# Other banks for the scan parts, and another way to add the last blocks, in the last five steps of a hybrid decoder step

## The chip, the core and the metric

The kernel runs on one core of a Trainium2 chip. The metric is the device time of one execution in microseconds (us), the median of several runs. TensorE (PE in the rows) multiplies matrices and writes its results to PSUM, which has 8 banks of 128 x 512 floats here; VectorE (DVE), ScalarE (ACT) and GpSimd (POOL) do elementwise work; SyncE (SP) issues DMAs, and so does GpSimd. Each engine works through a stream of its own in order, and engines wait for each other by semaphores.

## The reference

Two layers run over 16 meta tokens with 1024 prompt tokens, and over 8 sample tokens, with the same weights. Layer 0 is gated linear attention (GLA), layer 1 a Mamba-2 state-space mixer (SSD). Only the end of layer 1 matters here:

```python
def ssd_chunk_step(S, inp):
    x, dt, a, Bm, Cm = inp
    ...
    y = jnp.einsum('bijg,bijgr,bjgrp->bigrp', cb, lmat * dt[:, None], x)
    y = y + jnp.einsum('bign,bgrpn->bigrp', Cm, S) * jnp.exp(acum)[..., None]
    ...
    S = jnp.exp(a_last)[..., None, None] * S + jnp.einsum('bjgn,bjgr,bjgrp->bgrpn', Bm, w, x)
    return S, y
...
    y = y + d_skip.astype(f32).reshape(SSD_GROUPS, SSD_HPG)[..., None] * x
    y = y.reshape(bsz, l, SSD_DINNER) * jax.nn.silu(z)
    yg = y.reshape(bsz, l, SSD_GROUPS, SSD_DINNER // SSD_GROUPS)
    yg = yg * lax.rsqrt(jnp.mean(yg * yg, axis=-1, keepdims=True) + NORM_EPS)
    y = yg.reshape(bsz, l, SSD_DINNER) * w_norm.astype(f32)
    out = y.astype(h.dtype) @ w_out
...
        x = x + rmsnorm(y, post_norm[i]).astype(x.dtype)
```

So per block of tokens: the scan gives an own part (within the block) and a part from the state; skip term, gate by z, norm over a group of 512 channels, output projection, a norm over the 1024 columns of the sum over groups, and the addition to the residual stream.

## The kernel before

The tokens are cut into 9 blocks: block 0 holds 8 sample rows and 16 meta rows, blocks 1 to 8 hold 128 prompt tokens each. Blocks 0 to 4 are group 0, blocks 5 to 8 group 1. The channels are cut into 4 units. An event is a unit and a block; this text writes "step 3.6" for unit 3, block 6, and steps 2.8, 3.5, 3.6, 3.7 and 3.8 are the last five. All matrix products run in pieces of 4 bytes split into a high and a low part.

TensorE does two things in turn: the input projections ("pieces", `Pieces`, banks 0 to 2), which fill every gap until they are done, and the scan steps of `Ssd`. The order of all work is one list, made by `Plan.skeleton`; every engine walks through it and takes its own tasks. When step 2.8 begins the pieces are finished, so from there on only the steps are left. In a late step the tasks come in this order: decays of the next step (ScalarE), scan (L2499, L2502, L2509), gates (transposes of z, L2588), loads, inputs of the next step (L2359 to L2361), products of the step before, turn (transposes of the gated output, L2621), square, and for unit 3 the tasks r_square, r_add, r_out that end a block one or two steps back.

The banks of the scan: `X` (bank 3) takes the inputs, `M` (bank 4) B turned and C B, `Y[0]` and `Y[1]` (banks 5 and 6) the own part and the part from the state, `SU` (bank 7) the new state part and, up to step 2.8, also the transposed z and the turned output. `Y[0]` and `Y[1]` are also where `pe_products` (L2640, matmuls at L848: 24 of them, two halves of 512 columns) builds the output projection. `banks_free` makes a scan wait until VectorE has added the products before it (`added`), and `pe_products` waits until VectorE has summed all scan parts issued so far (`y_summed`, L2546). In steps 3.5 to 3.8 the transposed z goes to bank 0 and the turned output to bank 1, which the pieces have left.

VectorE per step: skip term (L2523), state decay and new state (L2531, L2534), part from the state (L2538), own part (L2542), sum (L2546), gate (L2602), inputs of the next step (L2387 to L2401), the addition of the products times the row's root into `y_acc` (L2145, two halves), the low part of the turned output (L2639). Weights are split by ScalarE (L872) and VectorE (L881); two of the last unit's four weights can't be split before products 2.8 are done, since they share their place.

The end of a block: ScalarE sums squares (L1035), GpSimd takes the root in three instructions (L1047, L1050, L1053), VectorE scales the rows by root and norm weight (L1071). Blocks 0 to 4 are then added to the stream in DRAM by a DMA of GpSimd's with addition (`accumulate`, L1004). Blocks 5 to 8 are treated otherwise (`added_here`): SP loads the stream's rows into `last_rows` (L990), VectorE adds (L1077), SP stores (L1009).

## Time and profile before

| | us |
|---|---|
| median of 3 runs | 1531.34 (1528.44 to 1532.91) |
| profiled execution | 1527.04 |
| its span, first to last instruction | 1525.3 |
| TensorE busy | 1422.1 (93%) |
| VectorE busy | 1170.3 (77%) |
| ScalarE busy | 837.6 (55%) |
| GpSimd busy | 241.8 (16%) |
| mean granted TensorE clock | 0.982 |

The page's row of 40 slices shows TensorE at 9 tenths or more nearly everywhere, and at 8 and 5 in the last two slices (38 us each). Time counts from the span's start. A row of the timeline gives start, duration, engine, line, operation, output and inputs, count, and in brackets how long the engine was idle before it and what released it. Starts are exact to about 0.1 us, the ends of matmuls are modelled; a pair of neighbouring starts tells more than a duration. An idle engine costs only where the chain that ends last goes through it.

### The profile page before, as it was taken

The page shows a single profiled execution, that of the slowest core. Times are in us where ns is not written, and L with a number is a line of the kernel's source. Part 1 is how long each engine was busy: PE and PEld are TensorE (multiplying, and loading weights), DVE is VectorE, ACT ScalarE, POOL GpSimd, SP SyncE. Part 2 cuts the span into 40 slices and gives each one's busy share as a digit, 9 for nine tenths or more (in the row PEclk, how much of TensorE's full clock was granted, in tenths as well). Part 3 has the DMA queues.
Part 4 walks back from the last instruction along what each step waited for, and adds up shares of the span by engine and source line. Part 5 has one row for each costly group of instructions (what it writes and reads, how often), then busy time and mean ns, then how long its engine had stood idle before and what let it go on. Part 6 is the DMA issues. An engine that isn't in the chain of part 4 may idle for free. (4 is left out here: it accounts for less than half of the span.)

```text
span 1525.3 us, 31313 instructions
## 1 busy us (share of the span) xinstructions
PE 1422.1 (93%) x11554; PEld 1181.4 (77%) x11554; DVE 1170.3 (77%) x2592; ACT 837.6 (55%) x1877; POOL 241.8 (16%) x421
## 2 busy tenths in 40 slices
PE   6999998799999969999999999989999999999985
PEld 5989887667888759898888988867777777777754
DVE  4566687767777987968886998976879787687775
ACT  4745555365656545546565754654666474655451
POOL 5010122011422100011120220220012110000012
PEclk9999999999999989999999999999999999999998
DMA  7474556255576343458844855742675665555541
GB/s 201 129 222 127 184 174 219 79 170 166 156 200 191 105 129 96 139 125 222 250 119 134 275 149 157 226 128 78 195 226 150 179 180 151 173 153 156 174 139 62
DMA packets 284162, 247.34 MB, mean 162 GB/s; under 512 B 32696, under 2 KB 250908, under 8 KB 283340
## 3 DMA queue, kind: packets, MB, share of 16 engines
q1 hardware_dynamic: 274348, 212.51, 47.0%
q0 software_dynamic: 9664, 32.84, 7.9%
q8 instruction: 93, 1.52, 0.4%
q14 instruction: 57, 0.47, 0.1%
HBM read 184.59 MB, written 65.00 MB: 164 GB/s over the span
## 5 line engine op out<-in xcount | busy, mean ns | idle before, releaser
L1452 PE MATMUL bank<-h,w 128*128 128x268 f32 (+1 forms) x4752 | 834.7, 330 | 23.1 <-ACT w L863 16.2
L1452 PEld LDWEIGHTS bank<-h,w 128*128 128x128 f32 x4752 | 701.0, 191 | 100.9 <-issue 24.7
L879 DVE TENSOR_TENSOR w<-w_raw,w 128x1024 fp32r<-128x1024 f32 x132 | 160.9, 1219 | 38.0 <-ACT w L863 37.6
L848 PE MATMUL bank<-s_w_out,s_yt_hi 128*128 128x512 f32 (+2 forms) x544 | 169.8, 402 | 3.8 <-DVE s_ys L2546 3.8
L863 ACT ACTIVATE w<-w_raw 128x1024 fp32r<-128x1024 f32 x132 | 138.7, 1051 | 7.9 <-DMA w_raw<-in_ssd_w_in_dram 7.7
L1530 DVE SCALAR_TENSOR_TENSOR conv<-before_conv,cw,conv 128x260 f32<-128x260 f32 (+2 forms) x216 | 125.3, 580 | 4.2
L848 PEld LDWEIGHTS bank<-s_w_out,s_yt_hi 128*128 128x128 f32 (+2 forms) x544 | 97.0, 182 | 30.8 <-issue 4.4
L848 PE MATMUL bank<-g_w_out,g_ot_hi 128*128 128x512 f32 (+2 forms) x288 | 97.5, 427 | 1.5 <-DVE g_ot_lo L2088 1.3
L848 PE MATMUL bank<-s_w_out,s_yt_lo 128*128 128x512 f32 x240 | 95.6, 398 | 0.0
L2630 ACT ACTIVATE s_yt_hi<-bank 128x512 fp32r<-128x512 f32 (+1 forms) x36 | 20.1, 558 | 124.7 <-PE bank L2621 124.6
L2333 ACT ACTIVATE s_decay<-s_decay,t_ac 128x128 f32<-128x128 f32 (+1 forms) x288 | 85.5, 379 | 1.2
L1498 ACT ACTIVATE conv<-bank,cw 128x268 f32<-128x268 f32 (+1 forms) x72 | 45.9, 637 | 71.6 <-PE bank L1452 55.0
L2308 POOL TENSOR_SCALAR s_ymean<-s_ysum 128x1 f32<-128x1 f32 (+1 forms) x36 | 18.4, 512 | 380.7 <-ACT squares L2611 380.5
L1783 POOL TENSOR_SCALAR g_omean<-g_osum 128x1 f32<-128x1 f32 (+1 forms) x36 | 16.8, 466 | 387.1 <-ACT squares L2060 387.0
L2291 POOL DMA_DIRECT2D out_dram<-s_sample_state x32 | 25.1, 784 | 302.9 <-DVE s_sample_state L2445 302.9
L1602 DVE SCALAR_TENSOR_TENSOR stage<-stage,conv 128x268 f32<-128x268 f32 (+1 forms) x72 | 37.3, 518 | 40.5 <-ACT stage L1559 40.2
L848 PEld LDWEIGHTS bank<-g_w_out,g_ot_hi 128*128 128x128 f32 (+2 forms) x288 | 53.2, 188 | 19.2 <-DVE g_ot_lo L2088 3.1
L1821 ACT ACTIVATE g_decays<-g_decays 128x1024 f32<-128x1024 f32 (+1 forms) x36 | 35.2, 978 | 57.1 <-DVE g_decays L1809 57.1
L2145 DVE SCALAR_TENSOR_TENSOR y_acc<-bank,s_yrstd,y_acc 128x512 f32<-128x512 f32 (+1 forms) x54 | 39.5, 745 | 34.6 <-PE bank L848 34.3
L1871 ACT ACTIVATE g_vr_turned<-bank 128x512 f32<-128x512 f32 (+1 forms) x36 | 21.3, 591 | 74.0 <-PE bank L1859 74.0
L1490 ACT ACTIVATE conv<-bank 128x268 f32<-128x268 f32 (+1 forms) x72 | 32.7, 454 | 40.5 <-PE bank L1452 36.2
L2509 PEld LDWEIGHTS bank<-s_xdt,s_decay 128*32 128x32 f32 (+1 forms) x2112 | 33.7, 109 | 27.3 <-issue 27.3
(258 smaller groups left out, 2465.5 us busy)
## 6 DMA issues: line engine op xcount, KB each, us to landing
w_raw<-in_ssd_w_in_dram SPq DMA_DIRECT2D x80, 512.0 KB, 4.3
w_raw<-in_gla_w_in_dram SPq DMA_DIRECT2D x48, 512.0 KB, 4.5
s_decay<-kept_acd SPq DMA_DIRECT2D x32, 512.0 KB, 6.4
w_raw<-in_ssd_w_out_dram SPq DMA_DIRECT2D x30, 512.0 KB, 4.0
g_chunk<-kept_gq SPq DMA_DIRECT2D x32, 448.0 KB, 5.1
s_chunk<-kept_sq SPq DMA_DIRECT2D x32, 384.0 KB, 4.8
kept_sq<-stage SPq DMA_DIRECT2D x80, 134.0 KB, 4.4
kept_sq<-stage SPq DMA_DIRECT2D x40, 256.0 KB, 4.9
```

The source lines that it names most:

```text
L848: last = pe.matmul(bank[0:r, :], yt[a][:, k, 0:r], wo[:, b, 512 * half:512 * half + 512], start=(k + a + b == 0), stop=(k == tiles - 1 and ...
L863: act.activation(self.part(i, 0), self.raw(i), ACT.Copy).then_inc(self.w_hi, 1)
L879: dve.tensor_tensor(self.part(i, 1), self.raw(i), hi, ALU.subtract).then_inc(self.w_lo, 1)
L1452: last = pe.matmul(bank[:, 0:n], w[:, p.tile % 2, a, k, :], h[:, b, k, c:c + n], start=(i == 0), stop=(i == len(terms) - 1))
L1490: act.activation(self.work(i)[:, 0:n], bank[:, 0:n], ACT.Tanh, scale=0.5).then_inc(self.tanhed, 1)
L1498: act.activation(self.work(i)[:, 0:n], bank[:, 0:n], ACT.Identity, scale=m["cw"][:, 3, a:a + 1], bias=m["cw"][:, 4, a:a + 1])
L1530: return dve.scalar_tensor_tensor(out=u[:, off:n], in0=x[:, k:k + w], scalar=cw[:, k, a:a + 1], in1=u[:, off:n], op0=ALU.mult, op1=ALU.add)
L1602: dve.scalar_tensor_tensor(out=self.slot(i)[:, 0:n], in0=self.slot(i)[:, 0:n], scalar=1.0, in1=self.work(i)[:, 0:n], op0=ALU.add, op1=ALU. ...
L1821: act.activation(E, E, ACT.Abs).then_inc(self.dabs, 1)
L2145: return dve.scalar_tensor_tensor(out=y, in0=bank, scalar=rstd, in1=y, op0=ALU.mult, op1=ALU.add)
L2333: last = act.activation(L[0:n, r, :], L[0:n, r, :], ACT.Relu, scale=-1.0, bias=ac[0:n, s, h:h + 1])
L2509: last = pe.matmul(self.Y[0][rows, r * HD:(r + 1) * HD], G[0:n, r, rows], t["xdt"][0:n, r * HD:(r + 1) * HD], start=True, stop=True)
```

## The change

In steps 2.8 and 3.5 to 3.8 (`LATE`):

- The scan's own part goes to bank 0 and the part from the state to bank 2; the transposed z and the turned output share bank 1. For step 2.8 both leave `SU`.
- The scan no longer waits for the products' addition, but for the pieces' banks, `y_summed` and `s_new` of the step before, and in step 2.8 for the turned output of step 2.7. The transposes of z wait for L2639 of the step before.
- The products wait for the previous products' addition and for the states kept so far, no longer for the sum of the scan just issued.

Blocks 5, 6 and 7 are added by GpSimd's DMA like blocks 0 to 4. Only block 8 stays in SBUF: VectorE multiplies its rows by the norm weight in two halves while the squares and the root are made (`weigh`), then multiplies each half by the root and adds the stream's rows in one instruction (`add_last`); SP stores the halves apart. At the end of the list, r_add of block 7 moves ahead of products 3.8.

```diff
-        end = [(1, ("products", 0)), (1, ("r_add", -1)), (1, ("r_out", -1)), (1, ("r_in", 0)), (1, ("r_square", 0)),
+        end = [(1, ("r_add", -1)), (1, ("products", 0)), (1, ("r_out", -1)), (1, ("r_in", 0)), (1, ("r_square", 0)),
                (1, ("r_add", 0)), (1, ("r_out", 0))]
...
     def added_here(self, L, s):
-        return (L, group_of(s)) == (1, 1)
+        return (L, s) == (1, STEPS - 1)
...
+    def weigh(self, dve, L, s):
+
+        row, o = self.m["y"][:, s, :], oev(U - 1, s)
+        self.h_free(dve)
+        for half in range(2):
+            cols = slice(512 * half, 512 * half + 512)
+            dve.wait_ge(self.added_to[L], 2 * o + half + 1)
+            dve.tensor_tensor(self.weighed_rows()[:, cols], row[:, cols], self.m["pw"][:, cols],
+                              ALU.mult).then_inc(self.r_scaled, 1)
+
+    def add_last(self, dve, L, s):
+
+        job, x = ("r", L, s), self.place()
+        dve.wait_ge(self.rooted, self.jobs[job] + 1)
+        dve.wait_ge(self.r_scaled, self.adds[(L, s)] + 1)
+        dve.wait_ge(self.r_in, 16)
+        for half in range(2):
+            cols = slice(512 * half, 512 * half + 512)
+            dve.scalar_tensor_tensor(out=x[:, cols], in0=self.weighed_rows()[:, cols], scalar=self.rstd(job),
+                                     in1=x[:, cols], op0=ALU.mult, op1=ALU.add).then_inc(self.r_added, 1)
...
+    def last_banks_free(self, pe, u, s):
+
+        e = ev(u, s)
+        self.pieces.all_free(pe)
+        if (u, s) == self.LATE[0]:
+            pe.wait_ge(self.yt_lo, self.issued[("scan", u, s)]["turn"])
+        pe.wait_ge(self.y_summed, e)
+        pe.wait_ge(self.s_new, e)
+
+    LATE = [(U - 2, STEPS - 1)] + [(U - 1, s) for s in GROUP_STEPS[1]]
...
+    def own(self, u, s):
+        return self.pieces.banks[0] if self.late(u, s) else self.Y[0]
+
+    def from_state(self, u, s):
+        return self.pieces.banks[2] if self.late(u, s) else self.Y[1]
...
     def z_bank(self, u, s):
 
-        return self.pieces.banks[0] if self.last_unit(u, s) else self.SU
+        return self.pieces.banks[1] if self.late(u, s) else self.SU
...
-            if self.last_unit(u, s):
-                self.pieces.all_free(pe)
+            if self.late(u, s):
                 pe.wait_ge(self.gated, e)
+                if (u, s) != self.LATE[0]:
+                    pe.wait_ge(self.yt_lo, oev(u, s))
...
     def pe_products(self, pe, u, s):
         pe.wait_ge(self.yt_lo, oev(u, s) + 1)
-        pe.wait_ge(self.y_summed, self.issued[("products", u, s)]["scan"])
+        scans = self.issued[("products", u, s)]["scan"]
+        if scans > ev(*self.LATE[0]):
+            pe.wait_ge(self.y_summed, ev(*self.LATE[0]))
+            pe.wait_ge(self.s_kept, U - 1 if self.late(u, s) else U - 2)
+            pe.wait_ge(self.added, 2 * oev(u, s))
+        else:
+            pe.wait_ge(self.y_summed, scans)
```

TensorE, step 3.6, from its scan to the first of products 3.5 (bank numbers are those of the text; `s_added`: products added; `s_y_summed`: scan parts summed; `s_yt_lo`: L2639 done). Before:

```order
L2499 MATMUL bank6<-states,s_chunk 128x512 [waits s_y_summed,s_s_new,s_yt_lo,s_added]
L2502 MATMUL bank7<-s_xw,s_b_turned 128x512 [waits s_b_turned,s_xw_ready]
L2509 MATMUL bank5<-s_xdt,s_decay 32x64 [waits s_attn]
L2588 MATMUL bank0<-ident,s_z 128x128 [waits piece_free2,piece_free1,s_gated,piece_free0,s_z_in0]
L2359 MATMUL bank3<-ident,s_chunk 128x128 [waits s_answered,s_cb_masked,s_gated,s_skipped,s_ck_in1]
L848 MATMUL bank5<-w,s_yt_hi 128x512 [waits s_y_summed,s_yt_lo]
```

And with the change:

```order
L2553 MATMUL bank2<-states,s_chunk 128x512 [waits s_y_summed,piece_free2,s_s_new,piece_free1,piece_free0]
L2556 MATMUL bank7<-s_xw,s_b_turned 128x512 [waits s_b_turned,s_xw_ready]
L2563 MATMUL bank0<-s_xdt,s_decay 32x64 [waits s_attn]
L2643 MATMUL bank1<-ident,s_z 128x128 [waits s_yt_lo,s_gated,s_z_in0]
L2389 MATMUL bank3<-ident,s_chunk 128x128 [waits s_answered,s_cb_masked,s_gated,s_skipped,s_ck_in1]
L852 MATMUL bank5<-w,s_yt_hi 128x512 [waits s_s_kept,s_added,s_y_summed,s_yt_lo]
```

The instructions stand in the same places; the scan has left banks 5 and 6, and the first product waits no longer for the sum of this step's scan.

VectorE, from the gate of step 3.8 to the end of its stream. Before:

```order
L2602 TENSOR_TENSOR s_ys<-s_ys,bank0 128x512 [waits s_z_turned,s_y_summed]
L2145 SCALAR_TENSOR_TENSOR y_acc<-bank5,s_yrstd,y_acc 128x512 [waits s_out_done,s_rooted]
L2145 SCALAR_TENSOR_TENSOR y_acc<-bank6,s_yrstd,y_acc 128x512 [waits s_out_done]
L2639 TENSOR_TENSOR s_yt_lo<-bank1,s_yt_hi 128x512 [waits s_yt_hi]
L1071 SCALAR_TENSOR_TENSOR y_acc<-y_acc,stats,norm_weight 128x1024 [waits row_rooted,row_pw_in]
L1077 TENSOR_TENSOR last_rows<-last_rows,y_acc 128x1024 [waits r_in,row_r_scaled]
L2145 SCALAR_TENSOR_TENSOR y_acc<-bank5,s_yrstd,y_acc 128x512 [waits s_out_done,s_rooted]
L2145 SCALAR_TENSOR_TENSOR y_acc<-bank6,s_yrstd,y_acc 128x512 [waits s_out_done]
L1071 SCALAR_TENSOR_TENSOR y_acc<-y_acc,stats,norm_weight 128x1024 [waits row_rooted,row_pw_in]
L1077 TENSOR_TENSOR last_rows<-last_rows,y_acc 128x1024 [waits r_in,row_r_scaled]
L1071 SCALAR_TENSOR_TENSOR y_acc<-y_acc,stats,norm_weight 128x1024 [waits row_rooted,row_pw_in]
L1077 TENSOR_TENSOR last_rows<-last_rows,y_acc 128x1024 [waits r_in,row_r_scaled]
```

And with the change:

```order
L2657 TENSOR_TENSOR s_ys<-s_ys,bank1 128x512 [waits s_z_turned,s_y_summed]
L2175 SCALAR_TENSOR_TENSOR y_acc<-bank5,s_yrstd,y_acc 128x512 [waits s_out_done,s_rooted]
L2175 SCALAR_TENSOR_TENSOR y_acc<-bank6,s_yrstd,y_acc 128x512 [waits s_out_done]
L2691 TENSOR_TENSOR s_yt_lo<-bank1,s_yt_hi 128x512 [waits s_yt_hi]
L1106 SCALAR_TENSOR_TENSOR y_acc<-y_acc,stats,norm_weight 128x1024 [waits row_rooted,row_pw_in] x2
L2175 SCALAR_TENSOR_TENSOR y_acc<-bank5,s_yrstd,y_acc 128x512 [waits s_out_done,s_rooted]
L2175 SCALAR_TENSOR_TENSOR y_acc<-bank6,s_yrstd,y_acc 128x512 [waits s_out_done]
L1088 TENSOR_TENSOR last_rows<-y_acc,norm_weight 128x512 [waits s_added,piece_done]
L1088 TENSOR_TENSOR last_rows<-y_acc,norm_weight 128x512 [waits s_added]
L1099 SCALAR_TENSOR_TENSOR last_rows<-last_rows,stats 128x512 [waits r_in,row_r_scaled,row_rooted]
L1099 SCALAR_TENSOR_TENSOR last_rows<-last_rows,stats 128x512
```

The additions into `last_rows` of blocks 6 and 7 are gone (that of block 5, too, ahead of these rows), the scaling of block 7 stands before the last addition of products, and block 8 ends in four halves.

GpSimd, from the root of block 6 on. Before:

```order
L1047 TENSOR_TENSOR stats<-stats 128x1 [waits row_squared]
L1053 TENSOR_TENSOR stats<-stats,power 128x1 [waits row_meant]
L2308 TENSOR_SCALAR s_ymean<-s_ysum 128x1 [waits s_added,row_squared]
L2311 TENSOR_TENSOR s_yrstd<-s_ymean,power 128x1 [waits s_meant]
L1047 TENSOR_TENSOR stats<-stats 128x1 [waits row_squared]
L1053 TENSOR_TENSOR stats<-stats,power 128x1 [waits row_meant]
L2316 DMA out_3_dram<-s_sample_state 128x4x128 [waits s_s_kept]
L1047 TENSOR_TENSOR stats<-stats 128x1 [waits row_squared]
L1053 TENSOR_TENSOR stats<-stats,power 128x1 [waits row_meant]
```

And with the change:

```order
L1061 TENSOR_TENSOR stats<-stats 128x1 [waits row_squared]
L1067 TENSOR_TENSOR stats<-stats,power 128x1 [waits row_meant]
L1016 DMA out_0_dram<-y_acc 128x1024 [waits x1_out1,row_r_scaled]
L2338 TENSOR_SCALAR s_ymean<-s_ysum 128x1 [waits s_added,row_squared]
L2341 TENSOR_TENSOR s_yrstd<-s_ymean,power 128x1 [waits s_meant]
L1061 TENSOR_TENSOR stats<-stats 128x1 [waits row_squared]
L1067 TENSOR_TENSOR stats<-stats,power 128x1 [waits row_meant]
L1016 DMA out_0_dram<-y_acc 128x1024 [waits x1_out0,row_r_scaled]
L2346 DMA out_3_dram<-s_sample_state 128x4x128 [waits s_s_kept]
L1016 DMA out_0_dram<-y_acc 128x1024 [waits x1_out1,row_r_scaled]
L1061 TENSOR_TENSOR stats<-stats 128x1 [waits row_squared]
L1067 TENSOR_TENSOR stats<-stats,power 128x1 [waits row_meant]
```

The transfer of block 5 stands between the root of block 6 and that of the outputs of step 3.8, those of blocks 6 and 7 on both sides of the state's transfer.

## Rows read from the trace of the kernel before

**Rows 1.** Busy time by window: window, length, then each engine busy, its clock, DMA share.

```profile
1300.00:1400.00 100.00, 100.00 (x751) 78.20 (x750) 78.16 (x118) 53.21 (x117) 5.64 (x10) 1.00 0.52 155
...
1460.00:1480.00 20.00, 15.88 (x125) 11.61 (x124) 13.63 (x19) 7.94 (x20) 0.74 (x2) 0.91 0.48 166
```

**Rows 2.** Timeline, TensorE, late steps: start, us, line, tiles, count, idle before and releaser.

```profile
1437.80 1.10 PE L2499 MATMUL bank<-states,s_chunk 128*128 128x512 f32 x2 [1.46 <-issue]
...
1441.76 0.39 PE L2361 MATMUL bank<-s_chunk 128*128 128x128 f32 x2
1443.15 0.70 PE L848 MATMUL bank<-s_w_out,s_yt_hi 128*128 128x512 f32 x2 [1.00 <-DVE s_ys L2546]
...
1449.92 0.63 PE L2693 MATMUL bank<-ident,states 128*128 128x128 f32 x4 [0.50 <-DVE y_acc L2145]
1451.66 1.10 PE L2499 MATMUL bank<-states,s_chunk 128*128 128x512 f32 x2 [1.12 <-issue]
...
1457.08 0.70 PE L848 MATMUL bank<-s_w_out,s_yt_hi 128*128 128x512 f32 x2 [1.07 <-DVE s_ys L2546]
...
1468.29 0.63 PE L2359 MATMUL bank<-ident,s_chunk 128*128 128x128 f32 x4 [0.96 <-issue]
...
1471.60 0.70 PE L848 MATMUL bank<-w,s_yt_hi 128*128 128x512 f32 x2 [2.35 <-issue]
...
1478.80 0.60 PE L2621 MATMUL bank<-ident,s_ys 128*128 128x128 f32 x4
...
1484.90 0.70 PE L848 MATMUL bank<-w,s_yt_hi 128*128 128x512 f32 x2 [0.72 <-DVE s_ys L2546]
...
1490.56 0.60 PE L2621 MATMUL bank<-ident,s_ys 128*128 128x128 f32 x4
...
1499.03 0.70 PE L848 MATMUL bank<-w,s_yt_hi 128*128 128x512 f32 x2 [3.86 <-DVE s_ys L2546]
...
1506.23 0.60 PE L2621 MATMUL bank<-ident,s_ys 128*128 128x128 f32 x4
...
1508.24 0.74 PE L848 MATMUL bank<-w,s_yt_hi 128*128 128x512 f32 x2 [0.98 <-DVE s_yt_lo L2639]
```

**Rows 3.** Timeline, VectorE, steps 3.6 to 3.8 and the tail.

```profile
1467.51 0.68 DVE L2523 TENSOR_TENSOR s_ys<-bank,t_dskip 128x512 f32<-128x512 f32 x1
...
1480.74 0.69 DVE L2523 TENSOR_TENSOR s_ys<-bank,t_dskip 128x512 f32<-128x512 f32 x1
...
1498.92 0.69 DVE L2602 TENSOR_TENSOR s_ys<-s_ys,bank 128x512 f32<-128x512 f32 x1
...
1514.14 0.75 DVE L2145 SCALAR_TENSOR_TENSOR y_acc<-bank,s_yrstd,y_acc 128x512 f32<-128x512 f32 x1 [1.98 <-PE bank L848]
...
1516.12 1.22 DVE L1077 TENSOR_TENSOR last_rows<-last_rows,y_acc 128x1024 f32<-128x1024 f32 x1
1518.15 1.28 DVE L1071 SCALAR_TENSOR_TENSOR y_acc<-y_acc,stats,norm_weight 128x1024 f32<-128x1024 f32 x1 [0.80 <-POOL stats L1053]
1519.46 1.23 DVE L1077 TENSOR_TENSOR last_rows<-last_rows,y_acc 128x1024 f32<-128x1024 f32 x1
```

**Rows 4.** Timeline, TensorE, products 3.5 across the clock's rise.

```profile
1474.69 1.05 PE L848 MATMUL bank<-s_w_out,s_yt_hi 128*128 128x512 f32 x2
...
1475.97 0.67 PE L848 MATMUL bank<-w,s_yt_hi 128*128 128x512 f32 x2
```

**Rows 5.** Timeline, GpSimd, the roots.

```profile
1482.62 0.19 POOL L1050 TENSOR_SCALAR stats<-stats 128x1 f32<-128x1 f32 x1
...
1511.57 0.55 POOL L1053 TENSOR_TENSOR stats<-stats,power 128x1 f32<-128x1 f32 x1
...
1516.23 1.17 POOL L1050 TENSOR_SCALAR stats<-stats 128x1 f32<-128x1 f32 x1
```

**Rows 6.** Nine transfers of L1004, issue to landing; GpSimd's queue in 440 to 450.

```profile
DMA to landing us min/median/max: 5.4/6.5/7.8
...
q0 software_dynamic: 144, 0.52, 34.0%
```

More of the change, by code:

```diff
@@ L651, in _ @@
                 rows.scale(dve, *at)
+            elif name == "r_square" and rows.added_here(*at):
+                rows.weigh(dve, *at)
+            elif name == "r_add" and rows.added_here(*at):
+                rows.add_last(dve, *at)
             elif name == "r_add":
@@ L2178, in __init__ @@
                     count["gates0"] += 1
-                elif name in count and not (name == "turn" and self.last_unit(u, s)):
+                elif name in count and not (name == "turn" and self.late(u, s)):
                     count[name] += 1
@@ L2508, in pe_scan @@
                 rows = slice(j, min(j + SUB, n))
-                last = pe.matmul(self.Y[0][rows, r * HD:(r + 1) * HD], G[0:n, r, rows],
+                last = pe.matmul(self.own(u, s)[rows, r * HD:(r + 1) * HD], G[0:n, r, rows],
                                  t["xdt"][0:n, r * HD:(r + 1) * HD], start=True, stop=True)
@@ L2558, in z_bank @@
     def z_bank(self, u, s):
-        return self.pieces.banks[0] if self.last_unit(u, s) else self.SU
+        return self.pieces.banks[1] if self.late(u, s) else self.SU
     def y_bank(self, u, s):
-        return self.pieces.banks[1] if self.last_unit(u, s) else self.SU
+        return self.pieces.banks[1] if self.late(u, s) else self.SU
     def pe_gates(self, pe, u, s):
```

52 lines of the change are left out of this document (29 added, 23 removed).

## The prediction

> **What bounds the kernel now.** I read the busy time by windows first. Up to 1400 us TensorE is never idle and its granted clock is 1.00; from 1460 to 1480 it works 15.88 of 20 us and its clock is 0.91 [rows 1]. So only the last steps have room, and the change touches only them. The timeline of TensorE says where the room is. I write "step 3.6" for unit 3, block 6. In each late step TensorE issues the scan matmuls of the step, the transposes of z, the inputs of the next step, then the 24 products of the step before (L848), then the turn (L2621). The products always stand behind a gap: 1.00 us at 1443.15, released by VectorE's L2546, the last sum of the scan; 2.35 at 1471.60; 3.86 at 1499.03 [rows 2]. The reason is in the code: L2499 and L2509 write the two banks in which the products are built, so products of step s-1 must wait until VectorE has read the scan parts of step s, and the next scan must wait until VectorE has added the products (a gap of 1.12 before the scan at 1451.66) [rows 2]. TensorE and VectorE take turns instead of overlapping. After the last products comes a serial tail on ScalarE, GpSimd, VectorE and one store.
>
> **The scan parts in other banks.** The order on each engine stays; waits go. I shift the landmarks of the timeline, one by one.
>
> Step 2.8. The scan starts at 1437.80 as before: it still waits for the turned outputs of step 2.7, whose bank (SU) it writes. The last two input matmuls start at 1441.76 and take 0.22, so products 2.7 start at 1441.98 instead of 1443.15: **1.2 us** [rows 2]. From scan to products the stream then takes 4.18 (1437.80 to 1441.98), the length that I use for every step with inputs.
>
> Step 3.5. The state transposes (1449.92) wait for the addition of products 2.7, move by 1.2 to 1448.75 and take 0.44. The scan then follows at 1449.2 instead of 1451.66, where it waited for L2639 of VectorE behind a weight conversion. Products 2.8 start 4.18 later, at 1453.4 instead of 1457.08: **3.7 us** in all [rows 2]. The new wait of the z transposes for L2639 costs nothing: at 1506.23 all that lies between a turn and the end of L2639 took under 2.0, so that after the turn at 1447.6, and with a weight conversion of 1.3 between, it ends by 1451; they come at 1452.1.
>
> Step 3.6. Here VectorE leads. Weights 2 and 3 of the last unit can be scaled only after products 2.8, and VectorE reaches the skip term, L2523, at 1467.51 [rows 3], 4.8 us after products 2.8 ended (1457.08 + 5.66); the inputs of step 3.7 wait for it (1468.29). All of that moves with products 2.8, by 3.7: L2523 runs from 1463.8 to 1464.5, the inputs end at 1465.4, and products 3.5 start there instead of at 1471.60: **6.2 us** in all. TensorE still idles here, about 1.6 us.
>
> The clock. Products 3.5 took 7.20 us (1471.60 to 1478.80) and products 3.7 took 7.20 (1499.03 to 1506.23), products 3.6 only 5.66 (1484.90 to 1490.56) [rows 2]. In the slow ones two matmuls take 1.05 us, the 1.2 GHz level, against 0.67 when it is over [rows 4]. They came behind the longest idle spells, 0.96 and 2.35 within 4.3 us, and 3.86. The longest spell left is 1.6, and before the change spells of 1.46 and 1.12 were followed by full speed. I take 5.66 for both, which gives 1.5 each: the turn of step 3.6 comes at 1471.1 instead of 1478.80, **7.7 us** in all.
>
> Step 3.7. Turn 0.45, then 4.18: products 3.6 start 4.6 after the turn, at 1475.7, instead of 6.1 after it (1484.90): **9.2 us** in all. VectorE's L2523 starts 1.9 after the turn [rows 3], before the inputs need it.
>
> Step 3.8 has no inputs. Scan, z and 0.45 of turn take 3.9, so products 3.7 start at 1485.3 instead of 1499.03, and with the clock full the turn of step 3.8 comes at 1491.0 instead of 1506.23: **15.2 us** in all. Check on VectorE: its gate L2602 ended 9.05 after the turn (1490.56 to 1499.61) [rows 2, 3], now 1.2 earlier, since one of the additions of L1077 is gone; the products end at 9.6. TensorE is the later one, narrowly. Products 3.8 follow 2.0 after the turn as before, through ScalarE and L2639.
>
> **Blocks 5, 6 and 7 added by GpSimd's transfers.** Three loads and three stores on SP's queue and three L1077 of 1.22 us on VectorE go. GpSimd gets three issues. In its queue the transfer of block 5 stands before the roots of step 3.8, the others before the root of block 8. Block 5's is issued at about 1485, and GpSimd is next needed near 1493, block 7's at 1497.5 against 1500.6: a slack of 8 and of 3 us covers them. The scaling of block 7 (L1071) now stands on VectorE before the additions of products 3.8; it waits for the root of block 7, which by the old distance of 5.9 us from the turn (1506.23 to 1512.12) [rows 5] comes at 1496.9, and by my working at 1496 to 1497, as one L1077 no longer holds GpSimd up. It ends by 1498.2, the second half of products 3.8 by 1499.0. The first half is added late, the second on time: nothing, or 0.5 at worst. Transfers of block 6 and 7 are issued at about 1496 and 1497.5; landing took 5.4 to 7.8 [rows 6], thus by 1505.3 at the latest if they don't queue.
>
> **The tail.** I count from VectorE's last addition, 1514.14, to the end, 1525.3: 11.2 us. Before, the root released VectorE 4.0 after it [rows 3]. The second took 1.17 because VectorE ran L1077 beside it (1516.12 to 1517.34); alone it takes 0.19 [rows 3, 5]. Then came 1.28 and 1.23 on VectorE, and 4.6 for the store and the end. Now VectorE weighs the two halves at 0.75 to 2.1 beside the squares. GpSimd wants to start at 1.6, gets through at about 2.2 and has the root at 3.1. Two halves of about 0.68 (half of 1.28) end at 4.5; with 4.6 behind it the end is at 9.1, 2.0 less. Against this, each accumulating transfer takes some 3.4 us of all 16 DMA engines (34.0% of 10 us for 0.52 MB) [rows 6]. Two of them started near 1497.5 are busy until about 1505, and the final stores, issued at 1502.8 and 1503.5, share the engines with them. I charge 0.7, between 0 and 1.5. Tail: **1.3 us**, between 0.5 and 2.0.
>
> The Trainium skill (SBUF, State Buffer, section Who interferes with whom) says that a VectorE instruction with two SBUF inputs and a GpSimd instruction that reads SBUF exclude each other. The trace agrees: L1050 took 1.17 beside one and 0.19 away from it [rows 5]. By that rule the new weighing can hold the last root up; that is the wait to 2.2 above.
>
> **Sum.** 15.2 + 1.3 = 16.5 us, with bounds 13 and 18.5. The profiled execution took 1527.04 (span 1525.3 and 1.74 around it), 4.3 below the median of 1531.34; it would come to 1510.5, and the median to 1531.34 - 16.5 = **1514.8**.
>
> **Rivals.**
>
> Clock still falling. The idle spells near 1463 and 1492 remain, and the clock goes down after them: 3.1 us stay lost, 1517.9. For it: four of five late gaps remain in some form. Against: gaps of this size were harmless before. The Trainium skill (TensorE: Matmul & The Clock Gate, A second HAM failure mode: psum-queue depth-cycling) speaks against the change here: frequent short idles between groups of matmuls are enough to make the clock swing. By it both losses stay.
>
> The transfers end last. If block 7's accumulation runs only after block 6's (landing 7.8 after 1496.0, then 7.8 more), it lands at 1511.6, against the last store at 1506.2: 5.4 more, 1520.2. For it: every transfer of this sort is on one queue, and SP's last wait includes them. Against: in the trace they landed in 5.4 to 7.8 while loads filled the engines; here little else runs.
>
> The next wait takes its place. VectorE is busy 13.63 of 20 us from 1460 to 1480 [rows 1], some 9.5 in a step of 14. If each of steps 3.5 to 3.8 loses 1.5 us to a VectorE or ScalarE result that I took to be early, 6 us of the gain are lost: 1520.8. For it: at step 3.8 the margin is under 2 us, and ScalarE's decays of the next step end late. Against: TensorE's own work is 10.3 a step (0.45 + 4.18 + 5.66), the longer.
>
> No freeing at all: the products start where they did and the tail alone gains, 1530. It would need a bank that is still shared; the order of instructions shows none.
>
> Slower than before. The clock stays at 1.2 GHz through the late blocks. At that level three matmuls take 1.28 (1474.69 to 1475.97) [rows 4], so a block of 24 takes about 10.2 instead of 5.66, 4.6 more; six blocks cost 27.5, and the time is 1542.3. It decides from 16.5 / 4.6 = 3.6 blocks on. Against it: with TensorE fuller than this the clock was 1.00 for a hundred microseconds [rows 1].
>
> **How the numbers follow.** Forecast 0.60 (its own range 1512 to 1518), clock 0.15, transfers 0.08, next wait 0.11, no freeing 0.04, slower 0.02. The predicted time is the forecast's, 1514.8. The range takes in the clock, transfers and next wait above, and the gain's upper bound with the runs' spread of some 2 us below: 1510.5 to 1521.5. Faster by over 0.3% (4.6 us, about what a measurement of this kernel can tell from no change) 0.94, within 0.3% 0.04, slower 0.02.
>
> **What would show it.** In the profile after, the gaps before L848's successors should be gone except one of about 1.6 us before the inputs of step 3.7 and the last one before products 3.8; products should start about 1441.9, 1453.4, 1465.4, 1475.7, 1485.3 and 1493; all six blocks should take 5.7; VectorE's last instruction should end near 1503.5 and the span be near 1509. If a granted clock below 1 stands in 1460 to 1490, the clock's term was wrong; if the last thing to land is GpSimd's, the tail's; if a gap moved to scans, waiting for xw or decay, the turn-taking only changed places.

## The result and the profile after

The changed kernel takes 1511.26 us, the median of 4 runs (1509.14 to 1515.21); the kernel before took 1532.12 beside it (1528.44 to 1533.45). The measured ratio is 0.9886, with a 95% interval from 0.9866 to 0.9905; the quotient of these two medians alone would be 0.9864, or 20.9 us less. The forecast was 1514.8, with a range from 1510.5 to 1521.5. The profiled execution took 1509.73, with a span of 1508.0: 17.3 us less than the 1525.3 before, where 16.5 were forecast. Two executions of the experiments below were far slower than the others of their kernel (3511.9 us, and 1602.62 us at a granted clock of 0.838) and are left out of the medians given there.

Windows of the kernel after, core 0 (columns as in [rows 1]):

```profile
1300.00:1400.00 100.00, 100.00 (x751) 78.22 (x750) 78.26 (x118) 53.27 (x117) 6.66 (x10) 1.00 0.51 155
...
1440.00:1460.00 20.00, 19.50 (x216) 15.36 (x213) 18.75 (x28) 10.62 (x25) 1.62 (x3) 1.00 0.59 190
1460.00:1480.00 20.00, 18.41 (x206) 13.79 (x205) 18.40 (x28) 13.41 (x38) 2.46 (x7) 1.00 0.21 61
1480.00:1500.00 20.00, 17.37 (x138) 12.97 (x136) 15.92 (x22) 7.24 (x19) 8.33 (x15) 1.00 0.34 53
```

From 1300 to 1400 nothing changed. From 1460 to 1480 TensorE works 18.41 us instead of 15.88 and VectorE 18.40 instead of 13.63 [rows 1], in the same 20 us: the two overlap now. The granted clock is 1.00 there instead of 0.91.

Timeline of TensorE, kernel after; L852 are the products (before: L848), L2673 the turn (L2621), L2752 the state transposes (L2693), L2389 the inputs (L2359), L2553 the scan (L2499), L2643 the transposes of z. It answers to [rows 2]:

```profile
1437.99 1.10 PE L2553 MATMUL bank<-states,s_chunk 128*128 128x512 f32 x2 [1.72 <-DVE s_yt_lo L2691]
...
1441.95 0.39 PE L2391 MATMUL bank<-s_chunk 128*128 128x128 f32 x2
1442.10 0.71 PE L852 MATMUL bank<-s_w_out,s_yt_hi 128*128 128x512 f32 x2
...
1448.85 0.63 PE L2752 MATMUL bank<-ident,states 128*128 128x128 f32 x4 [0.50 <-DVE y_acc L2175]
1449.31 1.02 PE L2553 MATMUL bank<-states,s_chunk 128*128 128x512 f32 x2
...
1453.37 0.71 PE L852 MATMUL bank<-s_w_out,s_yt_hi 128*128 128x512 f32 x2
...
1462.56 0.63 PE L2643 MATMUL bank<-ident,s_z 128*128 128x128 f32 x4 [0.19 <-DVE s_yt_lo L2691]
1464.59 0.63 PE L2389 MATMUL bank<-ident,s_chunk 128*128 128x128 f32 x4 [1.40 <-issue]
...
1465.30 0.71 PE L852 MATMUL bank<-w,s_yt_hi 128*128 128x512 f32 x2
...
1470.97 0.60 PE L2673 MATMUL bank<-ident,s_ys 128*128 128x128 f32 x4
...
1475.43 0.71 PE L852 MATMUL bank<-w,s_yt_hi 128*128 128x512 f32 x2
...
1481.10 0.60 PE L2673 MATMUL bank<-ident,s_ys 128*128 128x128 f32 x4
...
1484.79 0.72 PE L852 MATMUL bank<-w,s_yt_hi 128*128 128x512 f32 x2
...
1490.48 0.60 PE L2673 MATMUL bank<-ident,s_ys 128*128 128x128 f32 x4
...
1492.49 0.73 PE L852 MATMUL bank<-w,s_yt_hi 128*128 128x512 f32 x2 [0.97 <-DVE s_yt_lo L2691]
```

A row without a bracket means that the engine came straight from the work before. Five of six blocks of products now start so. In [rows 2] all of these starts had a wait in front of them. A block takes about 5.67 wherever it stands (1465.30 to 1470.97, 1475.43 to 1481.10).

| start of | before | forecast | after | gain forecast | gain measured |
|---|---|---|---|---|---|
| products 2.7 | 1443.15 | 1442.0 | 1442.10 | 1.2 | 1.05 |
| products 2.8 | 1457.08 | 1453.4 | 1453.37 | 3.7 | 3.71 |
| products 3.5 | 1471.60 | 1465.4 | 1465.30 | 6.2 | 6.30 |
| turn 3.6 | 1478.80 | 1471.1 | 1470.97 | 7.7 | 7.83 |
| products 3.6 | 1484.90 | 1475.7 | 1475.43 | 9.2 | 9.47 |
| products 3.7 | 1499.03 | 1485.3 | 1484.79 | 13.7 | 14.24 |
| products 3.8 | 1508.24 | 1493.0 | 1492.49 | 15.2 | 15.75 |
| end of the span | 1525.3 | 1508.8 | 1508.0 | 16.5 | 17.3 |

VectorE at the end, kernel after (L2175 was L2145, L1106 was L1071, L2657 was L2602); it answers to [rows 3]:

```profile
1488.55 0.69 DVE L2657 TENSOR_TENSOR s_ys<-s_ys,bank 128x512 f32<-128x512 f32 x1
...
1495.49 1.28 DVE L1106 SCALAR_TENSOR_TENSOR y_acc<-y_acc,stats,norm_weight 128x1024 f32<-128x1024 f32 x1 [1.86 <-POOL stats L1067]
1496.69 0.75 DVE L2175 SCALAR_TENSOR_TENSOR y_acc<-bank,s_yrstd,y_acc 128x512 f32<-128x512 f32 x1
1498.38 0.75 DVE L2175 SCALAR_TENSOR_TENSOR y_acc<-bank,s_yrstd,y_acc 128x512 f32<-128x512 f32 x1 [0.94 <-PE bank L852]
1499.05 1.28 DVE L1088 TENSOR_TENSOR last_rows<-y_acc,norm_weight 128x512 f32<-128x512 f32 x2
1501.34 1.41 DVE L1099 SCALAR_TENSOR_TENSOR last_rows<-last_rows,stats 128x512 f32<-128x512 f32 x2 [1.00 <-POOL stats L1067]
```

GpSimd in the same place (L1061 and L1064 were L1047 and L1050); it answers to [rows 5]:

```profile
1497.07 0.92 POOL L1016 DMA_DIRECT2D out_dram<-y_acc  x1
1499.97 0.41 POOL L1061 TENSOR_TENSOR stats<-stats 128x1 f32<-128x1 f32 x1 [1.98 <-ACT squares L1049]
1500.47 0.19 POOL L1064 TENSOR_SCALAR stats<-stats 128x1 f32<-128x1 f32 x1
```

Time from issue to landing in the kernel after, first GpSimd's three accumulating transfers (512 KB each, L1016, answering to [rows 6]), then SP's two final stores (256 KB each, L1023):

```profile
DMA to landing us min/median/max: 5.4/5.6/7.6
```

```profile
DMA to landing us min/median/max: 2.9/3.1/3.2
```

From the last addition (1498.38) to the end are 9.62 us, 11.16 before. Block 7's transfer is issued at 1497.07 and lands after 7.6, at 1504.7. The second store is issued at 1502.8 and lands last.

### The profile page after: what moved, and what is told of

Same layout as the page of the kernel before. It is cut to its first block and busy times, and to the rows that moved or that the text cites. A ratio compares the mean times of both kernels' runs of the same rounds, so it can differ in the third digit from the quotient of the medians.

```text
span 1508.0 us, 31302 instructions
## 1 busy us (share of the span) xinstructions
PE 1416.8 (94%) x11554; PEld 1179.1 (78%) x11554; DVE 1166.0 (77%) x2591; ACT 837.3 (56%) x1877; POOL 241.6 (16%) x424
## 5 line engine op out<-in xcount | busy, mean ns | idle before, releaser
L852 PE MATMUL bank<-s_w_out,s_yt_hi 128*128 128x512 f32 (+2 forms) x544 | 168.1, 398 | 2.0 <-DVE s_ys L2600 1.7
L852 PEld LDWEIGHTS bank<-s_w_out,s_yt_hi 128*128 128x128 f32 (+2 forms) x544 | 95.9, 180 | 28.4 <-issue 2.5
L852 PE MATMUL bank<-g_w_out,g_ot_hi 128*128 128x512 f32 (+2 forms) x288 | 97.2, 426 | 1.1 <-DVE g_ot_lo L2118 0.9
L852 PE MATMUL bank<-s_w_out,s_yt_lo 128*128 128x512 f32 x240 | 94.7, 395 | 0.0
L852 PEld LDWEIGHTS bank<-g_w_out,g_ot_hi 128*128 128x128 f32 (+2 forms) x288 | 52.9, 186 | 18.9 <-DVE g_ot_lo L2118 2.9
L2175 DVE SCALAR_TENSOR_TENSOR y_acc<-bank,s_yrstd,y_acc 128x512 f32<-128x512 f32 (+1 forms) x54 | 39.2, 745 | 19.1 <-PE bank L852 19.0
```

What stands on the lines that cost most here:

```text
L852: last = pe.matmul(bank[0:r, :], yt[a][:, k, 0:r], wo[:, b, 512 * half:512 * half + 512], start=(k + a + b == 0), stop=(k == tiles - 1 and ...
L2175: return dve.scalar_tensor_tensor(out=y, in0=bank, scalar=rstd, in1=y, op0=ALU.mult, op1=ALU.add)
```

## The experiments

**How they are compared.** The turn of step 2.7 lies ahead of all that the change touches. It came at 1435.74 in the kernel before, at 1435.66 in the kernel after, and between 1434.9 and 1443.8 in the experiments. So I read three numbers from the trace of one execution of each kernel: D, the distance from turn 2.7 to the start of products 3.8; E, from there to the end of the span; and T, from VectorE's last addition (L2175 or L2145) to the end. Before: D 72.50, E 17.06, T 11.16. After: D 56.83, E 15.51, T 9.62.

**The theory** is that of the prediction: the banks give all that is gained in the steps, the clock's 1.5 us a block among it, because the idle spells shrink; the transfers and the weighing give the tail. **Rivals**: the transfers free VectorE enough to give part of the steps' gain; the clock would have recovered anyway; the last transfer sets the end.

### The banks alone

The kernel before with the edits to banks and waits, the additions and stores of blocks 5 to 8 left as they were. The core of it:

```diff
+    def own(self, u, s):
+        return self.pieces.banks[0] if self.late(u, s) else self.Y[0]
+    def from_state(self, u, s):
+        return self.pieces.banks[2] if self.late(u, s) else self.Y[1]
...
-        pe.wait_ge(self.y_summed, self.issued[("products", u, s)]["scan"])
+        scans = self.issued[("products", u, s)]["scan"]
+        if scans > ev(*self.LATE[0]):
+            pe.wait_ge(self.y_summed, ev(*self.LATE[0]))
...
```

> The banks alone: the kernel before with the late steps' scan parts, z and turned outputs in the banks of the projections and the waits that go with it; blocks 5 to 8 are still loaded, added by VectorE and stored by SP. Theory (the end of turn-taking between scan and products is the gain): products 3.8 start within 0.5 us of where they do in the changed kernel (1492.5), 15.7 us earlier than before, and the tail is the old one of 11.2 us from VectorE's last L2145 to the end; span about 1503.7 to 1504 less nothing, that is 1498.4 + 11.2 = 1509.6, median about 1516. Rival (the three loads, VectorE additions and stores that went away freed the late steps): products 3.8 start near 1505 and no more than 4 us are gained.

Measured: 1515.12 us, ratio 0.9904 (0.9887 to 0.9921); D 56.97, E 17.07, T 11.17. Two of TensorE's gaps, the one before scan 2.8 and the one before products 3.8, and then VectorE's last addition:

```profile
1442.58 1.10 PE L2523 MATMUL bank<-states,s_chunk 128*128 128x512 f32 x2 [1.72 <-DVE s_yt_lo L2661]
...
1497.23 0.73 PE L848 MATMUL bank<-w,s_yt_hi 128*128 128x512 f32 x2 [0.98 <-DVE s_yt_lo L2661]
```

```profile
1503.13 0.75 DVE L2145 SCALAR_TENSOR_TENSOR y_acc<-bank,s_yrstd,y_acc 128x512 f32<-128x512 f32 x1 [1.98 <-PE bank L848]
```

The steps are as short as in the full change (56.97 against 56.83), and the tail is that of before. Products 3.8 start 4.7 us later than in the kernel after, but so does turn 2.7 (1440.26), by 4.6. The banks alone give 15.5 of the 17.3 us.

### The transfers, the order at the end and the weighing alone

The kernel before with the other edits; banks and waits as before.

```diff
     def added_here(self, L, s):
-        return (L, group_of(s)) == (1, 1)
+        return (L, s) == (1, STEPS - 1)
...
-        end = [(1, ("products", 0)), (1, ("r_add", -1)), ...
+        end = [(1, ("r_add", -1)), (1, ("products", 0)), ...
```

> The ends of the blocks alone: GpSimd's transfers for blocks 5 to 7, block 8 weighed early, r_add of block 7 ahead of products 3.8; scan parts, z and turned outputs stay in the old banks with the old waits. Theory: products 3.8 start at 1508.2 less at most 0.3, the tail is 9.6 instead of 11.2 us, span 1523.5, median about 1530. Rival (loads and additions were what held the steps): products 3.8 start 5 us or more earlier and the median is 1525 or less.

Measured: 1526.16 us, ratio 0.9977 (0.9964 to 0.999); D 69.69, E 15.70, T 9.79. The tail came about as expected (9.6), the steps did not: they shortened by 2.8, where 0.3 at most was expected. TensorE's last two long waits, and then the windows of those two blocks (the number before the last two is the granted clock):

```profile
1470.77 0.70 PE L852 MATMUL bank<-w,s_yt_hi 128*128 128x512 f32 x2 [2.36 <-issue]
...
1496.94 0.70 PE L852 MATMUL bank<-w,s_yt_hi 128*128 128x512 f32 x2 [2.60 <-DVE s_ys L2576]
```

```profile
1470.77:1477.98 7.21, 7.21 (x25) 5.67 (x26) 3.99 (x6) 0.00 (x0) 0.00 (x0) 0.76 0.08 24
...
1496.94:1502.60 5.66, 5.66 (x25) 4.56 (x26) 1.32 (x2) 0.00 (x0) 0.00 (x0) 1.00 0.45 84
```

Products 3.7 wait 2.60 instead of 3.86 [rows 2], since one addition of 1.2 is gone from VectorE in step 3.8, and behind the shorter wait the clock stays up: 5.66 instead of 7.20. Together that is the 2.8. So this part isn't worthless in the steps by itself; it is worthless there beside the banks, where TensorE no longer waits for VectorE in step 3.8. The parts alone give 15.5 and 4.2, together 17.2 by D and E: 2.5 are won by either.

### Without the weighing

The kernel after, with block 8 scaled and added in full rows behind its root (as before) and stored in one piece.

```diff
-            elif name == "r_square" and rows.added_here(*at):
-                rows.weigh(dve, *at)
-            elif name == "r_add" and rows.added_here(*at):
-                rows.add_last(dve, *at)
```

> The changed kernel, but block 8 ends in the old way: scaled by root and weight in one instruction of 1.28 us after the root, added in one of 1.22, stored whole. Theory: the root comes 0.2 us earlier than in the changed kernel since nothing of VectorE's is beside GpSimd, then 2.5 us on VectorE instead of 1.4, and one store that lands in 2.6 to 3.1: the tail grows from 9.6 to between 10.0 and 10.6 us. Rival (the weighing was no gain, since GpSimd is held up by it and the halved stores land later): tail 9.3 to 9.6.

Measured: 1511.17 us, ratio 0.9884 (0.9869 to 0.9899); D 56.87, T 10.02. GpSimd's first step of the last root, VectorE's last instruction, and the store (KB, then us to landing):

```profile
1501.67 0.18 POOL L1055 TENSOR_TENSOR stats<-stats 128x1 f32<-128x1 f32 x1 [1.97 <-ACT squares L1043]
```

```profile
1504.20 1.23 DVE L1106 TENSOR_TENSOR last_rows<-last_rows,y_acc 128x1024 f32<-128x1024 f32 x1
```

```profile
out_dram<-last_rows SPq DMA_DIRECT2D x1, 512.0 KB, 2.6
```

The root releases VectorE 2.80 after the last addition, with the weighing 2.96: L1061 takes 0.41 beside it instead of 0.18. VectorE's work behind the root is 2.55 without it (1502.88 to 1505.43) and 1.41 with it. So the weighing wins 1.0 up to VectorE's end. But the store of the whole block, issued at 1505.45, 1.0 before block 7's transfer lands (issued 1498.77, 7.7 to landing), needs only 2.6 us, and from VectorE's end to the span's end are 4.67, against 5.25 with halves. What is left is 0.4 in this pair and nothing against the second execution of the kernel after (below; T 10.04). Seven executions in this document end as the kernel after does, with VectorE done 4.37 or 4.38 after its last addition, and their T runs from 9.34 to 10.04. The 10.02 here lies within that, at the lower edge of what was expected, and the medians show no difference. So a gain of the weighing at the end of the kernel isn't shown.

### The order at the end

The kernel after, with the scaling of block 7 behind the additions of products 3.8, as before. Run twice, the second time beside the unchanged kernel after.

```diff
-        end = [(1, ("r_add", -1)), (1, ("products", 0)), (1, ("r_out", -1)), ...
+        end = [(1, ("products", 0)), (1, ("r_add", -1)), (1, ("r_out", -1)), ...
```

> The changed kernel with r_add of block 7 behind the additions of products 3.8, as in the kernel before. Theory: L1106 of block 7 runs after VectorE's last addition, beside GpSimd's first root instruction, which waits for it (0.4 to 1.3 us), the weighing is later by 1.2, and block 7's transfer is issued about 2 us after VectorE's last addition instead of 1.3 before it; landing takes 7.6, so that GpSimd's transfer lands last: tail 11.2 to 12.0 instead of 9.6. Rival (the place of r_add doesn't matter, as VectorE waits there anyway): tail 9.6 to 10.2.

Measured: 1515.13 us, ratio 0.9916 (0.9896 to 0.9935); turn 2.7 at 1443.75, D 56.83, E 16.82, T 10.93. GpSimd:

```profile
1508.71 0.85 POOL L1016 DMA_DIRECT2D out_dram<-y_acc  x1 [3.50 <-DVE y_acc L1106]
1509.29 0.49 POOL L1061 TENSOR_TENSOR stats<-stats 128x1 f32<-128x1 f32 x1
```

Block 7's transfer is issued 2.2 after the last addition (1506.47) instead of 1.3 ahead of it. It stands in GpSimd's queue before the last root, which comes out 1.3 later, 4.27 after the last addition instead of 2.96. It doesn't end last: issued at 1508.71 it lands after 5.4, at 1514.1, and the last store, issued at 1512.2, lands behind it. The expectation missed on both counts: T is 10.93 and not 11.2 to 12.0, and the order acts by the root, not by the landing that I had in mind. Up to VectorE's end it is worth 1.3 (5.69 instead of 4.37 after the last addition).

The median lies 3.9 above that of the kernel after (5.9 in the expectation below, which takes all four executions), though only 1.3 of it are in the last steps. To see whose the rest is:

> The kernel after, unchanged, beside e11_old_end_again, which is e4_old_end_order unchanged. In the profiled executions the turn of step 2.7, which lies before all that the change touches, came at 1435.66 us in the kernel after and at 1443.75 in e4_old_end_order, and e4's median lay 5.9 us above that of the kernel after, while its last steps were longer by 1.3 alone. Theory: the start of the last steps differs from execution to execution of the same kernel; then this run's turn 2.7 can lie anywhere between 1434.9 and 1443.8, its distance to products 3.8 is 56.8 and from there to the end 15.5, and in the medians the two kernels differ by 1.3, within some 2. Rival: the other order at the end changes something in the 1435 us before it (the transfers' and loads' timing), so that e4 is always late there: then turn 2.7 comes near 1436 here and near 1443 in e11_old_end_again, and the medians differ by 4 to 6.

> e4_old_end_order unchanged: the scaling of block 7 stands behind the additions of products 3.8. Theory (the start of the last steps differs from execution to execution): turn 2.7 anywhere between 1434.9 and 1443.8, then 56.8 to products 3.8 and 16.8 to the end, and a median 1.3 us above that of e10_after_again, within some 2. Rival (the order at the end moves the work ahead of it): turn 2.7 near 1443 again and a median 4 to 6 us above.

Measured, side by side: the kernel after 1512.73 (ratio 0.9899, 0.9882 to 0.9916), turn 2.7 at 1437.72, D 56.85, E 15.93, T 10.04; with the old order 1511.95 (0.9893, 0.9876 to 0.9911), turn 2.7 at 1435.95, D 56.83, E 16.72, T 10.83. The same kernel came to turn 2.7 at 1443.75 and at 1435.95. The rival, that the order at the end moves the work ahead, falls. The start of the last steps moves by up to 8 us between executions (these two were on two chips), and medians of four runs don't resolve 1.3 us: here the difference even has the other sign. D repeats within 0.05, VectorE's end too (5.68 and 5.69 after the last addition, against 4.38 and 4.37). From there to the end of the span it varies (4.96 to 5.66 in the seven executions named above), so that in T the order shows as 1.3 in the first pair and 0.8 in the second.

### Products 3.7 made to wait for the sums of the scan again

```diff
-            pe.wait_ge(self.y_summed, ev(*self.LATE[0]))
+            pe.wait_ge(self.y_summed, scans if (u, s) == (3, 7) else ev(*self.LATE[0]))
```

> The changed kernel, but products 3.7 wait again for the sum of the scan parts of step 3.8, as before the change; nothing else. Theory (the clock's fall came from the long wait): products 3.7 start at 1488.6 instead of 1484.8, 3.8 us later, and after this idle spell of about 3.8 us the granted clock falls, so that the 24 products take 7.2 us instead of 5.7: products 3.8 come 5.3 us later. Rival (the clock's fall before had to do with all the waits together, not this one): the 24 take 5.7, and products 3.8 come 3.8 us later.

Measured: 1518.62 us, ratio 0.9931 (0.9916 to 0.9945); D 62.20, which is 5.37 more than after. The wait, and the windows of the stretch before it and of the block:

```profile
1492.34 0.70 PE L852 MATMUL bank<-w,s_yt_hi 128*128 128x512 f32 x2 [3.56 <-issue]
```

```profile
1484.85:1492.34 7.49, 3.93 (x78) 2.39 (x76) 7.32 (x12) 2.65 (x7) 3.00 (x6) 1.00 0.17 14
1492.34:1499.56 7.22, 7.22 (x25) 5.67 (x25) 1.37 (x2) 0.00 (x0) 0.00 (x0) 0.76 0.31 60
```

The wait costs 3.8 (7.49 instead of 3.69 from the turn), the clock behind it 1.53 (7.22 instead of 5.69). One wait put back brings back both, as expected. The clock's loss hangs on this wait and not on the place in the program.

### Products 3.5 made to wait likewise

```diff
-            pe.wait_ge(self.y_summed, ev(*self.LATE[0]))
+            pe.wait_ge(self.y_summed, scans if (u, s) == (3, 5) else ev(*self.LATE[0]))
```

> The changed kernel, but products 3.5 wait again for the sum of the scan parts of step 3.6. They start at 1468.0 instead of 1465.3, and TensorE is idle for 1.4 and 2.6 us within about 5 us. Theory: clock falls as it did before (0.96 and 2.35 us there), the 24 products take 6.5 to 7.2 us, and products 3.6 come 3.5 to 4.2 us later than in the changed kernel. Rival (spells so short are harmless): 5.7 us, products 3.6 come 2.7 later at most; less, if steps behind it take it up.

Measured: 1515.95 us, ratio 0.9911 (0.9894 to 0.9927); D 61.56, 4.73 more than after. TensorE's gaps, then the windows:

```profile
1466.21 0.63 PE L2389 MATMUL bank<-ident,s_chunk 128*128 128x128 f32 x4 [1.40 <-issue]
...
1469.52 1.19 PE L852 MATMUL bank<-w,s_yt_hi 128*128 128x512 f32 x2 [2.35 <-issue]
```

```profile
1460.64:1469.52 8.88, 4.94 (x84) 3.20 (x83) 8.52 (x13) 7.37 (x18) 0.80 (x2) 0.88 0.45 135
1469.52:1477.32 7.80, 7.80 (x24) 6.18 (x25) 4.00 (x6) 0.00 (x0) 0.00 (x0) 0.70 0.02 7
```

The block starts 2.61 later (8.88 after the turn of step 3.5 instead of 6.27) and takes 2.13 more, 7.80 instead of 5.67. In the kernel before it took 1.5 more. The fall of the clock was expected, its size was not: 7.80 where 6.5 to 7.2, and 4.73 where 3.5 to 4.2 was expected. Here the clock was down already when the block began: the granted clock ahead of it is 0.88, and its first two matmuls show 1.19 instead of 0.70. All of the 4.73 stays until products 3.8; nothing downstream gives it back.

### Two transfers left out

The kernel after without the transfers of blocks 6 and 7; layer 1's part is missing from those two blocks of the output. SP's last wait no longer asks for these transfers.

```diff
+            elif name == "r_out" and at[0] == 1 and at[1] in (6, 7):
+                pass
```

> The changed kernel without the transfers of blocks 6 and 7: these blocks of the output lack layer 1's part. This measures what the accumulating transfers cost the end. Theory (they share the DMA engines with the last stores): the two last stores land in 2.6 us or less instead of 2.9 and 3.2, GpSimd has nothing else changed, and the tail is 0.3 to 0.7 us shorter than 9.6. Rival (the transfers were hidden, and my charge of 0.7 was wrong): no difference above 0.1. Third: the transfer of block 7 ends last: over 1 us shorter.

Measured: 1511.81 us, ratio 0.9881 (0.9867 to 0.9896); D 56.84, E 14.34, T 8.44. The two final stores (KB, us to landing):

```profile
out_dram<-last_rows SPq DMA_DIRECT2D x2, 256.0 KB, 2.0
```

VectorE ends at 1503.22, as long after its last addition as in the kernel after (4.36 and 4.37), and the span 4.1 later instead of 5.25. The transfers never land last (1500.8 and 1504.7 in the kernel after), yet beside them the final stores take 2.9 and 3.2 instead of 2.0: the end is 1.2 us later for them in this pair. That is more than the 0.3 to 0.7 expected; the third reading, over 1 us, has the size but not the cause. Over the seven executions that end alike, the way from VectorE's end to the end of the span is 4.96 to 5.66, so the price lies between 0.9 and 1.6, with one execution without the transfers against it.

### What is left in the gaps

In the kernel after, the scan of step 2.8 still waits 1.72 and the inputs of step 3.7 wait 1.40. Two edits take these on: the turned outputs of step 2.7 in bank 1, and the split of the last weight behind the skip term of step 3.6. First both, then the bank alone.

```diff
-        if (u, s) == self.LATE[0]:
-            pe.wait_ge(self.yt_lo, self.issued[("scan", u, s)]["turn"])
...
     def y_bank(self, u, s):
-        return self.pieces.banks[1] if self.late(u, s) else self.SU
+        return self.pieces.banks[1] if self.late(u, s) or self.ahead(u, s) else self.SU
+    def ahead(self, u, s):
+        return (u, s) == (U - 2, STEPS - 2)
...
             skip()
+        if (u, s) == (U - 1, 6):
+            self.W.low(dve, self.W.index[("out", (1, 1, U - 1, 3))])
```

> Towards a better kernel, two edits on the changed one. The turned outputs of step 2.7 go to bank 1, so that scan 2.8 waits no longer for L2691 of step 2.7 (a gap of 1.7 us); and VectorE splits the last weight behind the skip term of step 3.6 instead of ahead of it, on which the inputs of step 3.7 wait (a gap of 1.4 us). Theory: scan 2.8 starts at 1436.2 instead of 1438.0 and everything behind it moves by 1.8; products 3.5 move by 0.8 more; products 3.8 start near 1489.9, and the span is 2.5 us less than the changed kernel's. Rival (VectorE or ScalarE take up the time, b_turned of step 3.5 waits for ScalarE's decays): 1 us or less in all.

Measured: 1507.36 us (1506.22 to 1508.57), ratio 0.9855 (0.9841 to 0.987), the fastest kernel of this study; D 54.13, E 15.65. D is 2.70 less than in the kernel after (2.5 expected), and neither the gap before the scan nor the one before the inputs is there. The waits that are left up to the last turn:

```profile
1446.83 0.63 PE L2760 MATMUL bank<-ident,states 128*128 128x128 f32 x4 [0.67 <-DVE y_acc L2179]
...
1470.92 0.63 PE L2649 MATMUL bank<-ident,s_z 128*128 128x128 f32 x4 [0.17 <-DVE s_yt_lo L2699]
```

> The kernel after with one edit: the turned outputs of step 2.7 (unit 2, block 7) go to bank 1 instead of the bank SU, so that the scan of step 2.8 need not wait for VectorE's L2691; the order of every engine stays. All of it is also in e8_both, which in addition put the last weight's split behind the skip term of step 3.6. The distance from the turn of step 2.7 to the start of products 3.8 was 56.83 us in the kernel after and 54.13 in e8_both. Theory: the gap of 1.72 us before the scan goes and gives 1.5 (the addition before the state transposes gets 0.2 later, as in e8_both), and since VectorE's work of steps 3.5 and 3.6 hangs on products 2.7 and 2.8, it moves along: the gap of 1.40 before the inputs of step 3.7 stays 1.4, the clock stays at 1.00, and the distance is 55.2 to 55.4. Rival: VectorE leads there for its own work and doesn't move; then TensorE arrives 1.5 earlier and waits 2.9 instead of 1.4, the distance stays 56.8, or is 58 to 59 if the clock falls behind the longer wait as it did in e6_wait_35 (7.80 us for a block instead of 5.67).

Measured: 1510.05 us, ratio 0.9878 (0.986 to 0.9895); D 55.19, E 15.77. TensorE before the inputs of step 3.7:

```profile
1465.04 0.63 PE L2389 MATMUL bank<-ident,s_chunk 128*128 128x128 f32 x4 [1.44 <-issue]
```

The bank alone gives 1.64, as expected, and the gap stays at 1.4: VectorE's work in step 3.6 hangs on products 2.8 and moves along, as the prediction had said of the whole change. The split's place gives the other 1.06.

## Why the prediction was right

**The number.** The traces give 17.3 us where 16.5 were forecast, so the mechanism accounts for 0.8 of the 3.5 by which the median lies below the forecast. The rest isn't in the last steps: executions of one kernel differ ahead of them by several us. The gain was taken from 1531.34, the median of three executions; beside the experiments the kernel before had medians of 1528.50 to 1529.76 (26 executions in all), and beside the last of them the kernel after gave a ratio of 0.9899, some 15.4 us, with D and E together 16.8 less than before.

**Step 2.8 and step 3.5.** Both landmarks came within 0.1 us (1442.10, 1453.37), and the z transposes' new wait for the low half cost nothing, as said. **Step 3.6.** "Here VectorE leads" held: TensorE idles 1.59 (0.19 and 1.40), forecast 1.6, and the bank alone moved that gap without making it longer. This was the step on which most could have gone wrong, because a gain upstream of a wait for another engine counts only if that engine moves too.

**The clock.** Both blocks came down to 5.67 and 5.69, 3.0 us in all. Putting one wait back brought 1.53 back in one place and 2.13 in the other. So the term is shown, though its size is less sharp than it was put: 1.5 where the clock falls within the block, 2.1 where it is down ahead of it. In the kernel before, the two blocks stood so:

```profile
1471.60:1478.80 7.20, 7.20 (x24) 5.68 (x25) 4.00 (x6) 0.00 (x0) 0.00 (x0) 0.76 0.12 39
...
1499.03:1506.23 7.20, 7.20 (x25) 5.67 (x26) 1.32 (x2) 0.00 (x0) 0.00 (x0) 0.76 0.01 2
```

The Trainium skill (TensorE: Matmul & The Clock Gate, A second HAM failure mode: psum-queue depth-cycling) tells of a kernel that idles for short spells between its groups of matmuls so often that the clock swings; the prediction took this to mean that both losses stay. In this trace spells of 1.72, 0.50, 0.19, 1.40 and 0.97 remain in 57 us and the granted clock is 1.00 in each window from 1440 to 1500, so both losses went. Whether five such spells are frequent in the page's sense it doesn't say, and no run here tests it.

**Steps 3.7 and 3.8** were 0.4 too long together. The stream from scan to products is 4.06 (1449.31 to 1453.37), not 4.18: in [rows 2] its end lay behind a wait, and I took 0.22 for two input matmuls that need 0.15. Without inputs it is 3.69 with the turn, where I wrote 3.9. VectorE's gate in step 3.8 ends 8.1 after the turn (7.85 forecast), 1.2 ahead of the products' end (1490.48); that TensorE is the later one was right, and the missing L1077 makes the margin: with the banks alone the gate ends 9.38 after the turn, together with the products. It is no more than a margin, since D is 0.14 longer there.

**Transfers.** The root of block 7 came earlier than said, 4.9 after the turn instead of 5.9, and its scaling, done by 1496.8, held up only the first addition. Blocks 6 and 7 landed at 1500.8 and 1504.7, forecast at the latest 1505.3: right.

**The tail** is right in its sum and less so in its terms. Forecast: root 3.1, halves 1.4, store and end 4.6 + 0.7, together 9.8. Measured: 2.96, 1.41, 5.25, together 9.62. The 0.7 for the transfers is a mis-sized term: they cost 1.2, as the run without them shows. The sum came out by luck, because the 4.6, taken from a store of 512 KB, was too long by about as much; a half block's store without these transfers beside it ends in 4.1. By the Trainium skill (SBUF, State Buffer, Who interferes with whom) the weighing holds up the root: it does, but by 0.2 (L1061 takes 0.41 instead of 0.18), not by the 0.6 that I allowed.

**The rivals.** Clock still falling: no, though one wait of 2.35 put back beside the 1.40 was enough to bring it about. Transfers end last: no, in no run. The next wait takes its place: no. VectorE waits 0.89 for ScalarE's turned b (before 1478.68), where it waited 1.02 in the kernel before (before 1486.49), and the products hide it. What the prediction didn't see is that the second part of the change gives 2.8 in the steps by itself, by the same route, the wait and the clock behind it. That changes no sum here, since the banks take it all.

## What to carry to other kernels

When two engines take turns at shared banks, shift the landmarks one by one and ask at each wait whether the engine that is waited for moves too; gains of parts that shorten the same wait don't add, and neither does the clock's share behind it. A change of 1 us in a kernel whose upstream varies by several is read as a distance between two landmarks in the trace, not from medians. A bulk transfer that is hidden, in that it lands before the end, still costs the end if it makes the last store land later: look at the store's time to landing before making the chain ahead of it shorter. Whether it helps to move the transfer stays open: with the old order it was issued 2.81 instead of 5.05 us ahead of the first store, and the way from VectorE's end to the end of the span was no longer for it (5.24 and 5.15).
